# Bias strips of a streaming encoder step: sixteen partitions for each head, copied to DRAM from all 128

## The diff under test

The table of A is loaded by eight broadcast transfers, one for each head into 16 partitions, in place of one transfer into 8 partitions. VectorE spreads the table of B over 128 columns (a new small copy, `tab_done`), and the matmul and the three strip operations work on 128 partitions in place of 8. Partition 16h + r then holds the strip of head h, and writes it 8 times, in place of 128 times from partition h. The copies are issued after `nat_mm` has reached 1, in place of after all 24 slabs; in GpSimd's order they still stand behind the writes and reads of the modulation rows.

```diff
@@ -264,8 +264,8 @@
         "ada_mm", "row_act", "row_dve", "rest_out", "gates_out", "mod_in"))
     ss_zero, ss_done, var_done, rstd_done, xn_done = (sem(n) for n in (
         "ss_zero", "ss_done", "var_done", "rstd_done", "xn_done"))
-    ident_done, strip_mm, strip_done = (sem(n) for n in (
-        "ident_done", "strip_mm", "strip_done"))
+    ident_done, tab_done, strip_mm, strip_done = (sem(n) for n in (
+        "ident_done", "tab_done", "strip_mm", "strip_done"))
     turned, ht_act, ht_dve = sem("turned"), sem("ht_act"), sem("ht_dve")
     nat_mm, nat_act, nat_dve, wi_done = sem("nat_mm"), sem("nat_act"), sem("nat_dve"), sem("wi_done")
     doubled, strip_out = sem("doubled"), sem("strip_out")
@@ -273,6 +273,7 @@
     k_turned, k_act, k_dve, stored = sem("k_turned"), sem("k_act"), sem("k_dve"), sem("stored_nat")
     x_at = [KA + D * t for t in range(NT)]
     tab_a, strip_a, tab_b, hot_b, strip_b = (CA + 7168, STRIPS, CA + 7456, CA + 7472, STRIPS + STRIP_A)
+    tab_wide, COPIES = CA + 7856, P // HEADS
     junk = HT + 7296
     twice = X
 
@@ -373,7 +374,8 @@
             for i, name in enumerate(("g_mix_pre", "g_ffn_pre")):
                 pool.dma_start(T(R_G + 8 * i, KT), ins[name][0].rearrange("(t p) -> p t", p=P),
                                allow_slow_non_contiguous=True).then_inc(cols_in, 16)
-            pool.dma_start(T(tab_a, 2 * REL + 1, HEADS), ins["rel_bias_a"][0]).then_inc(tab_in, 16)
+            for h in range(HEADS):
+                pool.dma_start(T(tab_a, 2 * REL + 1, COPIES, COPIES * h), ins["rel_bias_a"][0, h].partition_broadcast(COPIES)).then_inc(tab_in, 16)
             pool.dma_start(T(tab_b, HEADS, BUCKETS), ins["t5_bias"]).then_inc(tab_in, 16)
             pool.dma_start(T(hot_b, STRIP_B, BUCKETS), ins["t5_onehot"]).then_inc(tab_in, 16)
             pool.wait_ge(var_done, 1)
@@ -393,9 +395,10 @@
                                    d_ada[c, D * (3 + j):D * (4 + j)].rearrange("(t p) -> p t", p=P),
                                    allow_slow_non_contiguous=True).then_inc(mod_in, 16)
             pool.wait_ge(strip_done, 3)
-            pool.wait_ge(slab_mm, NSLAB)
-            pool.dma_start(d_strip_a, view(T(STRIPS, 1, HEADS), [[0, P], [1, STRIP_A]])).then_inc(strip_out, 16)
-            pool.dma_start(d_strip_b, view(T(STRIPS + STRIP_A, 1, HEADS), [[0, P], [1, STRIP_B]])).then_inc(strip_out, 16)
+            pool.wait_ge(nat_mm, 1)
+            for dst, src, n in ((d_strip_a, strip_a, STRIP_A), (d_strip_b, strip_b, STRIP_B)):
+                pool.dma_start(dst.rearrange("h (r i) c -> (h r) i c", r=COPIES),
+                               view(T(src, 1), [[0, P // COPIES], [1, n]])).then_inc(strip_out, 16)
 
         @block.scalar
         def _(act):
@@ -436,8 +439,8 @@
 
             for i in range(KT):
                 if i == 2:
-                    pe.wait_ge(tab_in, 48)
-                    nc.tensor.matmul(B(7, STRIP_B, HEADS), T(tab_b, HEADS, BUCKETS), T(hot_b, STRIP_B, BUCKETS),
+                    pe.wait_ge(tab_done, 1)
+                    nc.tensor.matmul(B(7, STRIP_B), T(tab_wide, P, BUCKETS), T(hot_b, STRIP_B, BUCKETS),
                                      start=True, stop=True).then_inc(strip_mm, 1)
                 slab(i)
             pe.wait_ge(ident_done, 3)
@@ -483,12 +486,13 @@
         def _(dve):
             nc.vector.memset(T(R_SS, NT), 1.0).then_inc(ss_zero, 1)
 
-            dve.wait_ge(tab_in, 48)
-            tab = T(tab_a, 2 * REL + 1, HEADS)
-            nc.vector.tensor_scalar(T(strip_a, 511, HEADS), view(tab, [[0, 511]], 2 * REL), -1.0, None, ALU.mult).then_inc(strip_done, 1)
-            nc.vector.tensor_scalar(T(strip_a + 511, 257, HEADS), view(tab, [[-1, 257]], 2 * REL), -1.0, None, ALU.mult).then_inc(strip_done, 1)
+            dve.wait_ge(tab_in, 16 * (HEADS + 2))
+            nc.vector.tensor_copy(T(tab_wide, P, BUCKETS), view(T(tab_b, 1, BUCKETS), [[1, HEADS], [0, COPIES]])).then_inc(tab_done, 1)
+            tab = T(tab_a, 2 * REL + 1)
+            nc.vector.tensor_scalar(T(strip_a, 511), view(tab, [[0, 511]], 2 * REL), -1.0, None, ALU.mult).then_inc(strip_done, 1)
+            nc.vector.tensor_scalar(T(strip_a + 511, 257), view(tab, [[-1, 257]], 2 * REL), -1.0, None, ALU.mult).then_inc(strip_done, 1)
             dve.wait_ge(strip_mm, 1)
-            nc.vector.tensor_scalar(T(strip_b, STRIP_B, HEADS), B(7, STRIP_B, HEADS), -1.0, None, ALU.mult).then_inc(strip_done, 1)
+            nc.vector.tensor_scalar(T(strip_b, STRIP_B), B(7, STRIP_B), -1.0, None, ALU.mult).then_inc(strip_done, 1)
             dve.wait_ge(ss_done, NT)
             nc.vector.tensor_scalar(T(R_RSTD, NT), T(R_SS, NT), 1.0 / D, EPS, ALU.mult, ALU.add).then_inc(var_done, 1)
             dve.wait_ge(rstd_done, 1)
```

## The program it belongs to

```python
rel = q_pos[:, :, None] - k_pos[:, None, :]
bias = jnp.moveaxis(rel_table[:, jnp.clip(rel, -REL_CLIP, REL_CLIP) + REL_CLIP], 0, 1)   # A: one table of 257 per head
...
bias = t5_table[t5_bucket(sel_pos - q_pos[None, :, None])]                               # B: 32 buckets, shared table
```

## The kernel as it stood

| | |
|---|---|
| median of 3 runs | 1954.4 us (1951.17 to 1956.75) |
| the profiled execution's own time | 1946.45 us |
| span of its trace | 1944.7 us |
| PE busy | 1718.3 us (88%) |
| DVE busy | 819.8 us (42%) |
| ACT busy | 658.6 us (34%) |
| POOL busy | 169.6 us (9%) |
| queue of software DMA (GpSimd's) | 3984 packets, 10.31 MB |
| queue of hardware DMA (SP's) | 93408 packets, 135.18 MB |

### Its profile

The page is one execution under the profiler, slowest core; times in us unless marked ns, Lnnn a source line. Parts: engine busy times, 40 slices in busy tenths (PEclk is TensorE's granted clock), DMA queues, the critical chain, the costliest instruction groups (busy, mean ns, idle before and its releaser), DMA issues. The chain is left out here.

```text
span 1944.7 us, 23643 instructions
## 1 busy us (share of the span) xinstructions
PE 1718.3 (88%) x9145; PEld 1376.3 (71%) x9145; DVE 819.8 (42%) x1600; ACT 658.6 (34%) x1215; POOL 169.6 (9%) x292
## 2 busy tenths in 40 slices
PE   4996029999978998899999749999999999999997
PEld 1543029998436875566665349999999999787876
DVE  2111016665889997556443141111111111446454
ACT  2100014554669994333332151111111111343333
POOL 2010000000421101112110100000000000102020
PEclk9998559999989997889999969999999999999999
DMA  9444961112200003000000041111111111543442
GB/s 350 173 159 53 64 153 50 44 44 74 69 1 1 2 1 133 22 22 23 33 28 8 24 157 44 43 43 54 43 43 44 53 43 43 211 150 124 152 141 97
DMA packets 97474, 146.58 MB, mean 75 GB/s; under 512 B 13648, under 2 KB 72088, under 8 KB 95312
## 3 DMA queue, kind: packets, MB, share of 16 engines
q1 hardware_dynamic: 93408, 135.18, 20.8%
q0 software_dynamic: 3984, 10.31, 4.6%
HBM read 128.48 MB, written 18.95 MB: 76 GB/s over the span
## 5 line engine op out<-in xcount | busy, mean ns | idle before, releaser
L1404 PE MATMUL ps<-h_hi,w_hi 128*128 128x352 f32 x1056 | 341.6, 323 | 8.1 <-DVE w_lo L1444 8.1
L1404 PE MATMUL ps<-h_lo,w_hi 128*128 128x352 f32 x1056 | 339.2, 321 | 0.0
L1404 PE MATMUL ps<-h_hi,w_lo 128*128 128x352 f32 x1056 | 338.9, 321 | 0.0
L636 PE MATMUL ps<-ht_hi,wb_hi 128*128 128x352 f32 x384 | 128.2, 334 | 98.3 <-DVE ht_lo L673 98.3
L950 PE MATMUL ps<-arena 128*128 128x512 f32 (+5 forms) x464 | 182.9, 511 | 30.7 <-DVE small L1142 15.9
L1404 PEld LDWEIGHTS ps<-h_hi,w_hi 128*128 128x128 f32 x1056 | 198.8, 188 | 8.2 <-DVE w_lo L1444 8.2
L1404 PEld LDWEIGHTS ps<-h_lo,w_hi 128*128 128x128 f32 x1056 | 199.1, 189 | 0.0
L1404 PEld LDWEIGHTS ps<-h_hi,w_lo 128*128 128x128 f32 x1056 | 198.5, 188 | 0.0
L937 PE MATMUL ps<-arena 128*128 128x64 f32 (+2 forms) x1280 | 166.1, 268 | 8.0 <-DVE arena L1008 3.2
L937 PEld LDWEIGHTS ps<-arena 128*128 128x128 f32 (+2 forms) x1280 | 155.0, 186 | 12.3 <-DVE arena L1008 3.6
L1444 DVE TENSOR_TENSOR w_lo<-raw_weights,w_hi 128x1024 fp32r<-128x1024 f32 x44 | 53.7, 1223 | 233.6 <-ACT w_hi L1418 233.6
(11 more groups left out here) (192 smaller groups left out, 2487.2 us busy)
## 6 DMA issues: line engine op xcount, KB each, us to landing
raw_weights<-in_w_down SPq DMA_DIRECT2D x66, 512.0 KB, 3.3
arena<-in_w_ada SPq DMA_DIRECT2D x24, 1024.0 KB, 9.8
raw_weights<-in_w_gate SPq DMA_DIRECT2D x22, 512.0 KB, 3.7
raw_weights<-in_w_up SPq DMA_DIRECT2D x22, 512.0 KB, 3.7
arena<-in_w_in SPq DMA_DIRECT2D x16, 512.0 KB, 3.7
arena<-in_x_prompt SPq DMA_DIRECT2D x4, 1024.0 KB, 17.7
arena<-in_w_out SPq DMA_DIRECT2D x2, 2048.0 KB, 10.4
arena<-in_x_prompt SPq DMA_DIRECT2D x8, 512.0 KB, 3.5
```

The source lines that it names most:

```text
L636: mm = nc.tensor.matmul(B(3 * i + c, CH), w_cut[s % 2][a][:, P * i:P * i + P], h_cut[s % 2][b][:, CH * c:CH * c + CH], start=(k == 0 and n ...
L1404: mm = nc.tensor.matmul(B(3 * i + c, CH), cut[i][a][:, P * k:P * k + P], h[:, NTOK * k + CH * c:NTOK * k + CH * (c + 1)], start=(k == 0 an ...
```

## On the chip

The kernel now needs 4.9% less time.

The changed kernel took 1857.26 us (median of 4 runs, 1855.98 to 1860.07) against 1953.75 us before (4 runs, 1951.17 to 1956.75): a ratio of 0.9508, 95% interval 0.9489 to 0.9526. Its profiled execution was 1858.22 us.

What follows compares the result with a forecast made beforehand. Slow strip copies holding SP's stores were taken to bound the end of `front`; starting the next function at 197 us in place of 277.8 us removes 81 us, so 1954.4 - 81 gives 1873 us, range 1860 to 1890 us.

Steps and rivals of the forecast that it cites:

- What bounds: End of `front`, from about 183 us: strip copies fill the DMA engines until about 272 us, holding SP's stores.
- Where GpSimd issues the copies: GpSimd's queue in `front`: copies reached at 145.8 us, set by GpSimd's order, without the 29.0 us wait for the last slab.
- The copies' new length: Strip copies of 4608 KB at 175 GB/s: about 27 us, landing at about 173 us, before SP's stores at 177 us.
- SP's stores: End of `front`: 2 us for four small, 10 us for three of short rows, 8 us for rest; next function at 197 us.
- The baseline: Whole kernel: 1954.4 us before the change, less the 81 us removed from the gap, gives 1873 us.
- The tables at the start: Near the start: seven more table loads delay the tables some 5 us, counted as nothing because TensorE waits for slabs anyway.
- that the copies from 128 partitions still take some 60 us: Rival in GpSimd's queue: copies land at 206 us, leaving about 1885 us; no separate chance given.
- that they stay as slow as before and fight SP's stores: Rival: copies also fight last slabs, land as late as before; broadcast loads hold first slabs 6 us: 1960 us; slower 0.02.

## Afterwards

### Why the direction and the mechanism were right, and the size too small

The main cause: before, the two strip copies (4608 KB, written to DRAM from GpSimd's queue) read eight neighbouring partitions, which gave about 51 GB/s however early they were issued and with nothing beside them. They took about 97 us to land and kept DMA engines taken while the stores of the sync engine (SP) waited behind them, so that no engine computed for 95 us between `front` and the next function. Spread over 128 partitions and issued 29 us earlier they land within 15 us. With the spread alone the kernel took 1870.73 us (82.4 us faster), with the earlier issue alone 1921.28 us (31.9 us faster), with both 1857.26 us (96.5 us faster). That it is the neighbourhood, and not the number of partitions, is shown by copies from eight partitions four apart: 207 GB/s and 1861.71 us. That it is not the number of DMA engines at work is shown by the kernel before: with the second copy alone, GpSimd's queue took 47.6% of the engines' time, and the rate stayed at 48 GB/s.

Point by point:

- What bounds: the prediction said that the copies and SP's stores behind them hold the end of `front` from 183 us on. Right: the next function moved from 277.8 to 188.7 us, and the rest of the two traces is equal within 0.8 us. Too strong was only that the copies fill the DMA engines until about 272 us: from 243 to 266 us they took 47.6% of them, and still one store of short rows took SP 55.5 us to issue, until 269.3 us.
- Where GpSimd issues the copies: it said 145.8 us, set by GpSimd's own order and not by the wait for the first token tile. Measured 146.1 us.
- The copies' new length: it took the rate of an ordinary store from 128 partitions, 175 GB/s, which gave 27 us and a landing at 173 us. They took 15 us and landed at 161.1 us, at about 380 GB/s while both were under way. This step missed in size, and cost nothing: either landing is before SP's stores at 177 us. A rate worked out from the landing time of a 512 KB store was not the rate of these larger transfers.
- SP's stores: it estimated 2 us for the four small ones, 10 us for the three of many short rows and 8 us for the rest, and so a start of the next function at 197 us. They were issued in 1.2, 2.4 and 7.0 us, and the start came at 188.7 us, 8.3 us earlier. **This is the step that failed: the three stores of short rows were sized at 10 us and took 2.4 us.** `front` waits only until these stores are issued, and not until they have landed: its last store landed 8.5 us after its issue at 187.4 us, when the next function had begun. On free DMA engines the issue of 1024 short rows took 0.4 to 1.3 us. The prediction gave no row for its 10 us; in the kernel before these stores were seen only beside the slow copies. The term makes 7.6 of the 15.7 us by which the prediction was too high. With the measured start put into its sum, 1954.4 - 89.1 is 1865.3 us, so this step explains half of the miss and not all of it.
- The baseline: it took the gap from the one profiled execution (1946.45 us) and subtracted it from the median of the timed runs (1954.4 us). A second profile of the unchanged kernel, at 1952.44 us, had the copies take 4.7 us longer to land and a gap 4.6 us longer. The time that the change takes away itself varies between executions, and the profile read was of a short one. This is the likely source of most of the other 7.4 us (96.5 us measured, 89.1 us in the gap between the two traces): against the second profile the gap shrinks by 93.7 us (282.4 to 188.7 us). The timed runs themselves have no trace to show it, and other stretches vary by some us too, so for the medians the cause stays open. The prediction gave no term for it, and its lower end of 1860 us stood too high by 2.7 us; either of these two terms, put right, would have moved the range by more than that.
- The tables at the start: it said some 5 us later, and nothing for the end. The matmul of strip B came 3.2 us later, the first token projection 0.2 us.
- Its rivals: that the copies from 128 partitions still take some 60 us (they took 15 us), and that they stay as slow as before and fight SP's stores (with the spread but the late issue they ran beside these stores, and the second still landed 16.8 us after its issue).

### What to carry to other kernels

Here a transfer that read the same few neighbouring partitions again and again was slow whenever it was issued. Look in the DMA view at the busy share together with the rate: the slow copies took 95.9% of the engines' time at 51 GB/s, and the fast ones filled them too, at about 380 GB/s, so the rate is what tells them apart. Then place the source over many partitions, or at least apart, before moving the transfer in time: the spread alone brought 82.4 us, the earlier issue alone 31.9 us. When a gap is to be removed, look whether its length varies between executions; if it does, one profile does not give the size for the median. Where a block ends with stores whose landing it does not wait for, price their issue on free engines and not their landing.

### What the runs showed of the hardware

- Eight partitions gave about 51 GB/s to the DMA engines as neighbours (0 to 7), and about 207 GB/s with a step of four (0 to 28), in transfers that were otherwise alike.
- Transfers of one queue held up the issue on another: four stores of 4 KB on SP's queue took 48.0 us to issue beside the slow copies that were issued early, 20.8 us beside those of the kernel before, 4.1 us beside the fast copies and 1.2 us with none.
- One copy from eight partitions took 47.6% of the 16 DMA engines' time when alone, at 48 GB/s; two at once took 95.9%, at 51 GB/s. Twice the engine time brought hardly more rate.
- The same copy out of neighbouring partitions took 96.0 and 100.7 us to land in two profiled executions of one kernel.
